# Two transformer blocks on one core: weight loads as contiguous blocks, and modulation tiles at a pace per kind of turn

## Chip, cores and metric

One Trainium2 chip, one of its cores. The metric is the device time of one execution in microseconds; a profile is one execution recorded by the hardware profiler. The weights lie in HBM as f32; how the host arranges them before the launch is not part of the time.

## What is computed

`x`, 256 tokens of width 2048, goes through two blocks. The first joins attention (12 query heads, 4 key/value heads, with a context of 256 more tokens) with a Fourier mix; the second joins stick-breaking attention with a gated delta rule (16 heads each) and ends in a gated feed-forward part. All activations are small beside the weights: about 600 MB of weights pass through the core once.

```python
def first_block(x, c, ctx, c_ctx, w_ada, b_ada, norm_g, w_in, ...):
    silu_c = jax.nn.silu(c)
    shift, scale, gate = jnp.split(silu_c @ w_ada[l] + b_ada[l], 3, axis=-1)
    h = _modulate(_rmsnorm(xs, norm_g[l]), shift[:, None], scale[:, None])
    p = h @ w_l
    ...
    y_a = (attn * jax.nn.silu(z_a)) @ w_pa
    y_b = (_fourier_mix(u_b) * jax.nn.silu(z_b)) @ w_pb
    y = (g_a * y_a + g_b * y_b) @ w_o
    new_xs = xs + gate[:, None] * y
```

The second block takes six modulation vectors of 2048 elements, `silu(c_2) @ w_mod + b_mod`, with `w_mod` of 2048 x 12288. These, and the gate of the first block (the last third of `w_ada`), are products of one vector with a large matrix. They are called modulation below.

## The kernel before

**Turns.** The kernel is a list of 867 turns made by the class `Plan` (L148). A turn is one load of up to 128 x 1024 f32 (512 KB), that is eight weight tiles of 128 x 128, and their matmuls. A unit (L134) is one output tile of 128 features: 16 weight tiles in two turns of eight, for most. In the merge of the first block the units run `ga`, `gb` (gates, 8 + 8 tiles), `pa` (6 + 6) and `pb` (4), so a cycle for one n is seven turns and 48 tiles. `build` (L192) writes the order: turns 0 and 1 `v`, 2 to 49 `q` and `za` of 12 heads in turn, 50 to 65 `ub` and `zb`, 66 to 177 `ga`, `gb`, `pa`, `pb`, 178 to 209 `out1`; then the second block, with `pairs` (turns in which two units share a load), the long stage of stick and delta heads in periods of 14 turns, `pa2`, `ga2`, `gb2`, `pb2`, `out2`, and the feed-forward units `wg`, `wu`, `wd`. Accumulating banks of PSUM come from a ring of two, 7 and 6, in the stages that matter here: a unit can begin only when the unit two before it has been evicted (`claim` waits for the label `taken`).

**A turn on the engines.** ACT copies the f32 weights from `raw` to `whi`, rounded (function `hi`); DVE subtracts, `wlo` = `raw` - `whi`; TensorE (PE) multiplies `whi` with the upper and lower halves of the activations (512 columns) and `wlo` with the upper half (256 columns). Each engine runs one instruction stream in a fixed order. In iteration t ACT makes `hi` of turn t + 3 and then evicts ended units (`taken`, `p_x`, `p_y` and the like); DVE joins ended units, does the modulation tiles of turn t + 1, then `lo` of turn t + 2, then the rest.

**Loads.** `LOADS` (L472 to L500) lists them all in one order: a turn's weights, then the modulation tiles that the plan put on that turn. They go into seven buffers RAW in rotation. SP issues load r only when load r - 7 has been released (L504 ff.), by `lo` of its turn or by the modulation tile's own multiply. `src["w1"]`, `src["w_proj"]` and so on are laid out by unit: for each of 128 partitions a row of 16 tiles (8 KB; 22.5 KB for `w_down`), of which a turn takes 4 KB or less. `w_ada` and `w_mod` are plain matrices with rows of 8 and 48 KB, of which a modulation tile takes 4 KB. A turn of `pairs` takes two pieces of 2 KB for each partition.

**Modulation.** Seven sections of 32 tiles (16 in the depth, two halves). A tile is one DVE instruction, `acc` = `raw` * c + `acc` (`mod_tile`, L1555). When a section's tiles are done PE sums `acc` over the partitions by 16 small matmuls and DVE and ACT turn the result into `mod`, `shift` and so on. `place_mods` (L302) decides where tiles go: each turn has a rate, credit is added up, and every time it reaches one a tile is put on that turn. A section's sum follows its last tile, put off past some busy turns, and the three turns after a sum get no tile. The sum's `acc` must be free before the next section's first tile. The rate is 0.58 for `q`, `za` (0.2 for the first two heads), `ub`, `zb`, `ga`, `gb`, `pa` and `pb` (0 for the last `pa` and `pb`), 0.5 for `out1` up to its twelfth unit, 0.16 in the stick and delta stage and 0.5 after it.

Of the kernel before, what the change touches and what calls it, by code (L numbers as in the profile page):

```python
# [19 lines left out]
NR, NH, NL = 7, 5, 4  # L20
# [18 lines left out]
pool_zero pool_att pool_stick pool_delta  # L39
cols_in k1_in k1_rest k2_in xc_in0 xc_in1 xc_in2 xc_in3 xc_in4 kswap_in0 kswap_in1 qswap_in0 qswap_in1 xs_in0 xs_in1 xs_in2 spill_out h_in gc_out gcb_in  # L40
store0 store1 store2 store3 raw_in0 raw_in1 raw_in2 raw_in3 raw_in4 raw_in5 raw_in6""".split()


class Marks:


    def __init__(self, signals):
        self.signals, self.at, self.count, self.known = signals, {}, Counter(), False
# [9 lines left out]
    def on(self, *label):  # L58
        if not self.known:
            return None, 0  # L60
        name, value = self.at[label]
        return self.signals[name], value
# [77 lines left out]
class Turn:  # L140


    def __init__(self, t, source, tiles, shape=None, narrow=False):
        self.t, self.source, self.tiles, self.shape, self.narrow = t, source, tiles, shape, narrow
        self.cols = 512 if narrow else 128 * len(tiles)


class Plan:  # L148
# [18 lines left out]
    def single(self, rate, name, i, bank, rhs, weights, pieces, kt0=0, **more):  # L167
        u = Unit(name, i, bank, rhs, range(kt0, kt0 + sum(pieces)), **more)
        k = 0
        for p in pieces:  # L170
            self.turn(rate, weights[:, 128 * k:128 * (k + p)], [(u, kt0 + k + x) for x in range(p)])
            k += p
        self.finish(u)

    def pairs(self, rate, units, weights):
        for k in range(0, 16, 4):
            for i in range(0, len(units), 2):
                self.turn(rate, weights(i)[:, :, 128 * k:128 * k + 512].rearrange("u p c -> p u c"),
                          [(u, kt) for u in units[i:i + 2] for kt in range(k, k + 4)], shape=2)
        self.finish(*units)  # L180

    def base(self, name, i, t):
# [9 lines left out]
    def build(self):  # L192
        src, single = self.src, self.single
        w1, w2, wp = src["w1"], src["w2"], src["w_proj"]
        two = (8, 8)
        ring = itertools.cycle((7, 6))
        bank = lambda: next(ring)
        early = 0.58
        single(0, "v", 3, bank(), "both", w1[19], two, wide=True)
        for h in range(12):  # L200
            single(early if h > 1 else 0.2, "q", h, bank(), "x1", w1[h], two)
            single(early if h > 1 else 0.2, "za", h, bank(), "x1", w1[20 + h], two)
        for g in range(4):
            single(early, "ub", g, bank(), "x1", w1[32 + g], two)
            single(early, "zb", g, bank(), "x1", w1[36 + g], two)

        def gates(n):
            single(early, "ga", n, bank(), "x1", w1[40 + n], two)
            single(early, "gb", n, bank(), "x1", w1[56 + n], two)

        gates(0)
        gates(1)
        for n in range(16):
            single(early if n < 15 else 0, "pa", n, bank(), "w", wp[n, :, 0:1536], (6, 6))
            single(early if n < 15 else 0, "pb", n, bank(), "w", wp[n, :, 1536:2048], (4,), kt0=12)
            if n + 2 < 16:
                gates(n + 2)
        for n in range(16):
# [10 lines left out]
        rate = 0.16  # L229
# [60 lines left out]
        e = self.end("out1", 15)  # L290
# [36 lines left out]
def block_kernel(nc, src, out):  # L327
    es = ExitStack()
    marks = Marks({name: es.enter_context(nc.semaphore(name)) for name in SIGNALS})
    tell, lands, on = marks.tell, marks.lands, marks.on  # L330
    plan = Plan(src)
    TURNS, due, N = plan.turns, plan.due, len(plan.turns)
    E1, E2, DOWN0, LAST = (plan.end(*x) for x in (("out1", 15), ("out2", 15), ("wd0", 15), ("wd1", 15)))

# [58 lines left out]
    t = lambda name, k, n=256, dtype=F32: place(name, [128, n], dtype, at + int(1024 * k))  # L393
# [76 lines left out]

    LOADS = []

    def load(source, cols, label, shape=None):
        LOADS.append((source, cols, shape, label))
        return len(LOADS) - 1

    s_raw, kv_raw, w_raw, m_raw = {}, {}, {}, {}
# [16 lines left out]
    load_kv(8, 0)  # L494
    load_kv(8, 1)
    n_start = len(LOADS)
    for turn in TURNS:
        w_raw[turn.t] = load(turn.source, turn.cols, ("lo", 16 + turn.t), turn.shape)
        for k, m in enumerate(plan.mods.get(turn.t, ())):
            m_raw[turn.t, k] = load(m[4], 1024, ("m", *m[:1], *m[2:4]))  # L500
    raw = lambda r: RAW[r % NR]
    landed = lambda r: on("landed", r)

    def sp(e):  # L504
        e.dma_start(COLS[:, :], src["cols"]).then_inc(*lands("cols_in", "cols"))
        e.dma_start(K1[:, 0:256], src["k1"][:, 0:256]).then_inc(*lands("k1_in", "k1"))
        for i, kts in enumerate((slice(0, 2), slice(2, 6), slice(6, 10), slice(10, 14), slice(14, 16))):
            e.dma_start(XC[:, kts, :], src["xc"][:, kts, :]).then_inc(*lands(f"xc_in{i}", "xc", i))
        for r, (source, cols, shape, label) in enumerate(LOADS):
            if r >= NR:  # L510
                e.wait_ge(*on(*LOADS[r - NR][3]))
            o = raw(r)[:, 0:cols]
            if shape:
                o = o.rearrange("p (a b) -> p a b", a=shape)
            e.dma_start(o, source).then_inc(*lands(f"raw_in{r % NR}", "landed", r))
            if r == n_start - 1:
                e.dma_start(K1[:, 256:], src["k1"][:, 256:]).then_inc(*lands("k1_rest", "k1_rest"))
        for n in range(12, 16):
            e.wait_ge(*on("stored", n))
        e.wait_ge(*on("spilled"))  # L520
# [1715 lines left out]
def _lay_out(x):  # L2236

    perm = np.concatenate([np.arange(0, 32), np.arange(64, 96), np.arange(32, 64), np.arange(96, 128)])
    tiles = lambda w: np.ascontiguousarray(
        w.reshape(w.shape[0] // 128, 128, w.shape[1] // 128, 128).transpose(2, 1, 0, 3)).reshape(w.shape[1] // 128, 128, w.shape[0])  # L2240
    vec = lambda v: v.reshape(-1, 128).T
    w_in = x["w_in"][0]
    heads = w_in[:, :2048].reshape(2048, 16, 128)[:, :, perm].reshape(2048, 2048)
    d = {}
    t = tiles(heads)
    r = tiles(w_in[:, 2048:])
    d["w1"] = np.concatenate([t, r])
    d["w_proj"] = tiles(np.concatenate([x["w_proj_a"][0], x["w_proj_b"][0]]))
    d["w_out"] = tiles(x["w_out"][0])
    w2 = x["w_in_2"][0]  # L2250
    d["w2"] = tiles(np.concatenate([w2[:, :14336], w2[:, 14368:]], 1))
    d["w_ba"] = np.ascontiguousarray(w2[:, 14336:14368].reshape(16, 128, 32).transpose(1, 0, 2)).reshape(128, 512)
    for n, k in (("p_a", "p_a_2"), ("p_b", "p_b_2"), ("w_out2", "w_out_2"), ("w_gate", "w_gate_2"), ("w_up", "w_up_2"),
                 ("w_down", "w_down_2")):
        d[n] = tiles(x[k][0])
    d["a_log"], d["dt_bias"] = x["a_log_2"], x["dt_bias_2"]
    ada = x["w_ada"][0].reshape(16, 128, 6144)
    d["w_s"] = np.stack([ada[kt:kt + m, :, c:c + 128 * GROUPS[j][1]].transpose(1, 0, 2).reshape(128, 1024)
                         for j, sec, kt, m in _s_tiles() for c in (2048 * (1 - sec) + 128 * GROUPS[j][0],)])
    d["w_kv"] = np.zeros((len(_kv_tiles()), 128, 1024), np.float32)  # L2260
    for i, (u, m, k, n) in enumerate(_kv_tiles()):
        d["w_kv"][i, :, 0:128 * m * n] = d["w1"][12 + u:12 + u + m, :, 128 * k:128 * k + 128 * n].transpose(1, 0, 2).reshape(128, -1)
    d["w_ada"] = np.ascontiguousarray(x["w_ada"][0][:, 4096:])
    d["w_mod"] = x["w_mod_2"][0]
    fm = lambda a: a[0].reshape(256, 16, 128).transpose(2, 1, 0)
    d["xc"] = np.ascontiguousarray(np.concatenate([fm(x["x"]), fm(x["ctx"])], 2))
    cols = np.zeros((128, N_COLS), np.float32)

    def put(at, a):
        cols[:, at:at + a.shape[1]] = a  # L2270

    for at, n in ((C_C, "c"), (C_CC, "c_ctx"), (C_C2, "c_2"), (C_BADA, "b_ada"), (C_NG, "norm_g"), (C_FG, "final_g"),
                  (C_BMOD, "b_mod_2"), (C_N1, "norm1_w_2"), (C_N2, "norm2_w_2"), (C_QN, "q_norm_w_2"), (C_KN, "k_norm_w_2"),
                  (C_ON, "o_norm_w_2")):
        put(at, vec(x[n].reshape(-1)))
    put(C_QG, x["q_norm_g"].reshape(128, 1)[perm])
    put(C_KG, x["k_norm_g"].reshape(128, 1)[perm])
    put(C_CONV, x["conv_w_2"][0].reshape(4, 48, 128).transpose(2, 1, 0).reshape(128, 192))
    for q in range(4):
        cols[32 * q:32 * q + 2, C_SEL:C_SEL + 2] = np.eye(2)  # L2280
    cols[:, C_E32:C_E32 + 32] = np.tile(np.eye(32), (4, 1))
    cols[:, C_EPS], cols[:, C_E2] = EPS, EPS * EPS
    d["cols"] = cols
    d["k1"], d["k2"] = _constants()
    return d
# [16 lines left out]
```

## Time and profile before

| | us |
|---|---|
| median of 3 runs | 2801.92 (2800.24 to 2803.01) |
| profiled execution | 2796.57 |
| its span | 2794.7 |
| granted clock of TensorE, mean | 0.999 |
| PE busy | 2759.4 |
| DVE busy | 2048.6 |
| ACT busy | 1460.1 |

The page gives first the busy time of each engine over the span. Its part 2 cuts the span in 40 slices of 70 us; its part 6 lists DMA issues. Views of stretches count the same busy time between two moments. In a timeline an entry in brackets is the idle time of that engine before the instruction, and who released it. `ps` is a bank of PSUM, `raw` a buffer of a load. The ends of matmuls are modelled, so their starts are the firmer numbers.

### The profile page before, as it was taken

The numbers are of one execution on the slowest core, as the hardware profiler recorded it, in microseconds if no ns is written. First come the engines' busy times: TensorE is split into PE (matmuls) and PEld (weight loads), VectorE is DVE, ScalarE is ACT, GpSimd is POOL, SyncE is SP. The second block draws the span as 40 slices with busy tenths as digits, with TensorE's granted clock in tenths as the row PEclk, the third lists the DMA queues.
The fourth block names the chain that finished last, engine by engine and source line by source line (L and its number), as shares of the span: only waits on it lengthen the run. The fifth ranks groups of instructions, "written<-read, shape, count | busy, mean of one in ns | idle before, by whom it ended". The sixth has DMA issues, their size and how long they took to land.

```text
span 2794.7 us, 42931 instructions
## 1 busy us (share of the span) xinstructions
PE 2759.4 (99%) x16354; PEld 2384.1 (85%) x16354; DVE 2048.6 (73%) x3589; ACT 1460.1 (52%) x2414; POOL 379.5 (14%) x958
## 2 busy tenths in 40 slices
PE   7999999999999999999999999999999999999999
PEld 4778888888888888888888888888888888888888
DVE  4468878888987788888888877778976555555554
ACT  3465544445566666666666444545454443344443
POOL 0014300000002344434343320000000000000000
PEclk9999999999999999999999999999999999999999
DMA  9946668888955455555555678888856555555564
GB/s 359 349 160 217 221 216 284 294 304 307 308 167 203 163 176 177 180 172 177 176 182 178 219 235 271 295 290 286 276 179 225 185 186 190 192 186 193 183 198 142
DMA packets 183582, 621.84 MB, mean 223 GB/s; under 512 B 20288, under 2 KB 28752, under 8 KB 182736
## 3 DMA queue, kind: packets, MB, share of 16 engines
q1 hardware_dynamic: 173360, 605.62, 63.8%
q10 hardware_dynamic: 10016, 13.47, 1.5%
q8 instruction: 130, 2.13, 0.3%
q14 instruction: 76, 0.62, 0.1%
HBM read 612.70 MB, written 4.21 MB: 221 GB/s over the span
## 4 chain that ended last, share of the span: by engine, by line
PE 82%; DVE 7%; ACT 4%; POOL 3%; DMA 2%; issue 2%; ACTq 0%; SPq 0%; DVEq 0%
PE ps L96 81%; DVE wlo L111 2%; POOL small L111 2%; DMA raw<-in_w 1%; POOL small L114 1%; DVE acc L117 1%; PE ps L99 1%; ACT whi L102 1%; DVE c_y L117 1%; ACT sb_l L102 1%; DMA raw<-in_w_s 0%; ACT L105 0%; DMA xc<-in_xc 0%; ACT sb_z L102 0%; DMA q_sw<-q_g 0%
## 5 line engine op out<-in xcount | busy, mean ns | idle before, releaser
L96 PE MATMUL ps<-act,whi 128*128 128x512 f32 (+1 forms) x6560 | 1657.8, 392 | 6.8 <-DVE p_x L111 5.8
L96 PEld LDWEIGHTS ps<-act,whi 128*128 128x128 f32 (+1 forms) x6560 | 1176.0, 188 | 224.0 <-issue 8.0
L111 DVE TENSOR_TENSOR wlo<-raw,whi 128x1024 fp32r<-128x1024 f32 (+3 forms) x883 | 1039.2, 1186 | 19.5 <-ACT whi L102 15.1
L102 ACT ACTIVATE whi<-raw 128x1024 fp32r<-128x1024 f32 (+3 forms) x883 | 897.1, 1028 | 260.2 <-PE ps L96 103.0
L96 PE MATMUL ps<-act,wlo 128*128 128x256 f32 (+2 forms) x6416 | 972.3, 290 | 0.0
L96 PEld LDWEIGHTS ps<-act,wlo 128*128 128x128 f32 (+1 forms) x6416 | 868.7, 190 | 56.2 <-issue 9.2
L117 DVE SCALAR_TENSOR_TENSOR acc<-raw,c_act,acc 128x1024 f32<-128x1024 f32 x210 | 268.3, 1278 | 0.0
L114 POOL TENSOR_SCALAR small<-small 128x2 f32<-128x2 f32 (+3 forms) x316 | 138.7, 439 | 950.1 <-DVE small L114 820.2
L111 POOL TENSOR_TENSOR small<-small 128x2 f32<-128x2 f32 (+1 forms) x460 | 166.5, 362 | 345.0 <-ACT u_u L102 310.8
L111 DVE TENSOR_TENSOR w_u<-w_u,ps 128x256 f32<-128x256 f32 x44 | 18.4, 421 | 99.3 <-ACT w_u L102 99.3
L111 DVE TENSOR_TENSOR w_g<-w_g,ps 128x256 f32<-128x256 f32 x44 | 18.4, 421 | 93.4 <-ACT w_g L102 93.4
L117 DVE SCALAR_TENSOR_TENSOR h_res<-ps,mod,h_res 128x256 f32<-128x256 f32 x64 | 30.9, 483 | 68.3 <-PE ps L96 67.2
L102 ACT ACTIVATE w_u<-ps 128x256 f32<-128x256 f32 x44 | 16.8, 384 | 118.8 <-PE ps L96 118.8
L102 ACT ACTIVATE w_g<-ps 128x256 f32<-128x256 f32 x44 | 16.7, 384 | 118.7 <-PE ps L96 118.7
L111 POOL TENSOR_TENSOR small<-small,small 128x4 f32<-128x4 f32 (+1 forms) x160 | 69.8, 436 | 13.1
L96 PE MATMUL ps<-m_act,whi 128*128 128x512 f32 x256 | 64.4, 393 | 0.4 <-DVE m_act L117 0.4
L96 PEld LDWEIGHTS ps<-m_act,whi 128*128 128x128 f32 x256 | 46.0, 189 | 9.0 <-DVE m_act L117 0.8
L117 DVE SCALAR_TENSOR_TENSOR d_o<-ps,mod,h_res 128x256 f32<-128x256 f32 x16 | 7.7, 483 | 58.4 <-PE ps L96 58.4
L111 DVE TENSOR_TENSOR i_x<-i_x,ps 128x128 f32<-128x128 f32 x96 | 27.2, 284 | 31.2 <-PE ps L96 31.0
L96 PE MATMUL ps<-ff_act,whi 128*128 128x512 f32 x192 | 49.4, 392 | 0.0
L102 ACT ACTIVATE x_p<-ps 128x256 f32<-128x256 f32 x48 | 18.4, 384 | 57.0 <-PE ps L96 41.4
L117 DVE SCALAR_TENSOR_TENSOR c_y<-x_p,cols,c_y 128x256 f32<-128x256 f32 x96 | 45.9, 478 | 2.3
(328 smaller groups left out, 2299.7 us busy)
## 6 DMA issues: line engine op xcount, KB each, us to landing
raw<-in_w SPq DMA_DIRECT2D x418, 512.0 KB, 4.7
raw<-in_w_mod SPq DMA_DIRECT2D x192, 512.0 KB, 5.3
raw<-in_w_gate SPq DMA_DIRECT2D x88, 512.0 KB, 4.4
raw<-in_w_up SPq DMA_DIRECT2D x88, 512.0 KB, 4.1
raw<-in_w_s SPq DMA_DIRECT2D x64, 512.0 KB, 6.9
raw<-in_w_out SPq DMA_DIRECT2D x64, 512.0 KB, 5.8
raw<-in_w_down SPq DMA_DIRECT2D x64, 448.0 KB, 4.4
raw<-in_w_ada SPq DMA_DIRECT2D x32, 512.0 KB, 5.0
```

The lines of the kernel that those rows point to most:

```text
L96: return self.e.matmul(*args, **more)
L99: return self.e.transpose(*args)
L102: return self.e.activation(*args, **more)
L111: return self.e.tensor_tensor(*args)
L114: return self.e.tensor_scalar(*args)
L117: return self.e.scalar_tensor_tensor(*args, **more)
```

## The change

Two things. First, the host writes all turns' weights end to end into one array `w_turns`, and all modulation tiles into `w_mods`, both in the order of the loads; each load reads one contiguous block, 128 partitions of 4 KB or less one behind the other. A turn of `pairs` reads one piece for a partition, not two. `Turn` loses its shape, and the plan in the kernel is built from arrays of zeros that only have the shapes. Bytes, number of loads, buffers and waits are the same. Second, the rates in the first block: `q`, `za` 0.66 (0.2 for the first two heads as before), `ub`, `zb` 0.8, `ga`, `gb` 0.5, `pa` 0.37, `pb` 0.25 (0 for the last, as before). All other rates stay. By the planner's rules this puts sums of sections at turns 54, 119, 194, 401, 487, 551 and 635, where they were at 62, 117, 172, 339, 468, 532 and 616. The tiles of turns 0 to 65, 66 to 174, 175 to 209 and 210 to 469 become 40, 47, 12 and 52, where they were 34, 63, 12 and 51.

```diff
-    def __init__(self, t, source, tiles, shape=None, narrow=False):
-        self.t, self.source, self.tiles, self.shape, self.narrow = t, source, tiles, shape, narrow
+    def __init__(self, t, weights, tiles, narrow=False):
+        self.t, self.weights, self.tiles, self.narrow = t, weights, tiles, narrow
...
-                self.turn(rate, weights(i)[:, :, 128 * k:128 * k + 512].rearrange("u p c -> p u c"),
-                          [(u, kt) for u in units[i:i + 2] for kt in range(k, k + 4)], shape=2)
+                self.turn(rate, np.concatenate([w[:, 128 * k:128 * k + 512] for w in weights(i)], 1),
+                          [(u, kt) for u in units[i:i + 2] for kt in range(k, k + 4)])
...
-        early = 0.58
...
-            single(early if h > 1 else 0.2, "q", h, bank(), "x1", w1[h], two)
-            single(early if h > 1 else 0.2, "za", h, bank(), "x1", w1[20 + h], two)
+            single(.66 if h > 1 else 0.2, "q", h, bank(), "x1", w1[h], two)
+            single(.66 if h > 1 else 0.2, "za", h, bank(), "x1", w1[20 + h], two)
...
-            single(early, "ub", g, bank(), "x1", w1[32 + g], two)
-            single(early, "zb", g, bank(), "x1", w1[36 + g], two)
+            single(.8, "ub", g, bank(), "x1", w1[32 + g], two)
+            single(.8, "zb", g, bank(), "x1", w1[36 + g], two)
...
-            single(early, "ga", n, bank(), "x1", w1[40 + n], two)
-            single(early, "gb", n, bank(), "x1", w1[56 + n], two)
+            single(.5, "ga", n, bank(), "x1", w1[40 + n], two)
+            single(.5, "gb", n, bank(), "x1", w1[56 + n], two)
...
-            single(early if n < 15 else 0, "pa", n, bank(), "w", wp[n, :, 0:1536], (6, 6))
-            single(early if n < 15 else 0, "pb", n, bank(), "w", wp[n, :, 1536:2048], (4,), kt0=12)
+            single(.37 if n < 15 else 0, "pa", n, bank(), "w", wp[n, :, 0:1536], (6, 6))
+            single(.25 if n < 15 else 0, "pb", n, bank(), "w", wp[n, :, 1536:2048], (4,), kt0=12)
...
+    at_turn = at_mod = 0
     for turn in TURNS:
-        w_raw[turn.t] = load(turn.source, turn.cols, ("lo", 16 + turn.t), turn.shape)
+        block = src["w_turns"][at_turn:at_turn + 128 * turn.cols].rearrange("(p c) -> p c", p=128)
+        at_turn += 128 * turn.cols
+        w_raw[turn.t] = load(block, turn.cols, ("lo", 16 + turn.t))
         for k, m in enumerate(plan.mods.get(turn.t, ())):
-            m_raw[turn.t, k] = load(m[4], 1024, ("m", *m[:1], *m[2:4]))
+            m_raw[turn.t, k] = load(src["w_mods"][at_mod], 1024, ("m", *m[:1], *m[2:4]))
+            at_mod += 1
```

## Rows read from the trace of the kernel before

**Rows 1.** Page, parts 1 and 6: busy time by engine; issues, KB each, us to landing.

```profile
PE 2759.4 (99%) x16354; PEld 2384.1 (85%) x16354; DVE 2048.6 (73%) x3589; ACT 1460.1 (52%) x2414; POOL 379.5 (14%) x958
...
raw<-in_w SPq DMA_DIRECT2D x418, 512.0 KB, 4.7
```

**Rows 2.** Busy us by stretch: PE, PEld, DVE, ACT, POOL; PEclk, DMA share, GB/s.

```profile
60.00:135.00 75.00, 74.86 (x575) 52.64 (x574) 31.41 (x82) 28.13 (x47) 0.00 (x0) 1.00 0.92 349
200.00:356.00 156.00, 156.00 (x861) 130.72 (x860) 131.27 (x230) 81.62 (x149) 57.65 (x134) 1.00 0.66 218
356.00:420.00 64.00, 64.00 (x364) 54.95 (x363) 45.10 (x93) 26.69 (x44) 3.57 (x7) 1.00 0.66 216
...
440.00:690.00 250.00, 244.07 (x1404) 211.55 (x1403) 213.01 (x341) 122.03 (x204) 0.00 (x0) 1.00 0.87 301
690.00:780.00 90.00, 89.58 (x512) 78.44 (x512) 82.91 (x113) 51.96 (x79) 0.00 (x0) 1.00 0.90 296
840.00:1650.00 810.00, 803.97 (x4872) 707.07 (x4872) 662.75 (x1376) 508.41 (x936) 297.08 (x753) 1.00 0.55 184
```

**Rows 3.** Timeline of PE, stage pa/pb: start us, us, operation, count, [idle before <-releaser].

```profile
461.45 2.08 PE L96 MATMUL ps<-act,whi 128*128 128x512 f32 x8 [0.28 <-DVE p_x L111]
...
620.85 2.08 PE L96 MATMUL ps<-act,whi 128*128 128x512 f32 x8 [0.62 <-DVE p_x L111]
...
637.74 2.09 PE L96 MATMUL ps<-act,whi 128*128 128x512 f32 x8
...
653.19 1.09 PE L96 MATMUL ps<-act,whi 128*128 128x512 f32 x4
...
654.59 2.02 PE L96 MATMUL ps<-act,whi 128*128 128x512 f32 x8
...
671.37 2.02 PE L96 MATMUL ps<-act,whi 128*128 128x512 f32 x8
```

**Rows 4.** Waits from 440 to 700 us: us in total, times, longest us.

```profile
ACT whi L102 <- DMA raw<-in_w: 46.8, 31, 3.3
...
PE ps L96 <- DVE p_x L111: 5.8, 9, 1.3
```

**Rows 5.** Timeline of one cycle of the stage, 573 to 588.5 us.

```profile
574.26 1.22 DVE L111 TENSOR_TENSOR wlo<-raw,whi 128x1024 fp32r<-128x1024 f32 x1
...
575.73 1.28 DVE L117 SCALAR_TENSOR_TENSOR acc<-raw,c_act,acc 128x1024 f32<-128x1024 f32 x1
...
577.03 0.33 SPq L129 DMA_DIRECT2D raw<-in_w  x1
...
582.64 1.09 PE L96 MATMUL ps<-act,whi 128*128 128x512 f32 x4
...
583.59 1.06 ACT L102 ACTIVATE whi<-raw 128x1024 fp32r<-128x1024 f32 x1 [3.32 <-DMA raw<-in_w]
584.56 0.36 ACT L102 ACTIVATE p_x<-ps 128x256 f32<-128x256 f32 x1
584.96 0.42 DVE L111 TENSOR_TENSOR p_x<-p_x,ps 128x256 f32<-128x256 f32 x1 [2.55 <-ACT p_x L102]
...
585.52 2.08 PE L96 MATMUL ps<-act,whi 128*128 128x512 f32 x8 [1.32 <-DVE p_x L111]
```

**Rows 6.** Timeline around the section sum of turn 172, and PE behind it.

```profile
687.40 0.22 ACT L102 ACTIVATE shift<-mod 128x16 fp32r<-128x16 f32 x1 [2.50 <-DVE mod L111]
...
689.84 1.62 PE L96 MATMUL ps<-act,whi 128*128 128x512 f32 x6 [0.32 <-DVE p_x L111]
...
700.53 0.50 PE L96 MATMUL ps<-m_act,whi 128*128 128x512 f32 x1 [0.42 <-DVE m_act L117]
```

**Rows 7.** Waits of PE from 840 to 1650 us.

```profile
PE ps L96 <- DVE i_x L111: 4.0, 4, 1.9
```

**Rows 8.** Timeline of the q stage, DVE and PE, 200 to 356 us.

```profile
241.95 0.88 DVE L114 TENSOR_SCALAR prob<-prob,small 128x512 f32<-128x512 f32 x2
...
243.41 1.04 PE L99 MATMUL ps<-k,prob 128*128 128x128 f32 x8
```

More of the change, by code:

```diff
@@ L41 @@
 store0 store1 store2 store3 raw_in0 raw_in1 raw_in2 raw_in3 raw_in4 raw_in5 raw_in6""".split()
+SHAPES = {"w1": (72, 128, 2048), "w_proj": (16, 128, 2048), "w_out": (16, 128, 2048), "w2": (144, 128, 2048), "w_ba": (128, 512),
+          "p_a": (16, 128, 2048), "p_b": (16, 128, 2048), "w_out2": (16, 128, 2048), "w_gate": (44, 128, 2048), "w_up": (44, 128, 2048),
+          "w_down": (16, 128, 5632), "w_ada": (2048, 2048), "w_mod": (2048, 12288)}
 class Marks:
@@ L330, in block_kernel @@
     tell, lands, on = marks.tell, marks.lands, marks.on
-    plan = Plan(src)
+    plan = Plan({k: np.broadcast_to(np.float32(0), v) for k, v in SHAPES.items()})
     TURNS, due, N = plan.turns, plan.due, len(plan.turns)
@@ L471, in block_kernel, with load @@
     LOADS = []
-    def load(source, cols, label, shape=None):
-        LOADS.append((source, cols, shape, label))
+    def load(source, cols, label):
+        LOADS.append((source, cols, label))
         return len(LOADS) - 1
@@ L508, in sp @@
             e.dma_start(XC[:, kts, :], src["xc"][:, kts, :]).then_inc(*lands(f"xc_in{i}", "xc", i))
-        for r, (source, cols, shape, label) in enumerate(LOADS):
+        for r, (source, cols, label) in enumerate(LOADS):
             if r >= NR:
-                e.wait_ge(*on(*LOADS[r - NR][3]))
+                e.wait_ge(*on(*LOADS[r - NR][2]))
             o = raw(r)[:, 0:cols]
-            if shape:
-                o = o.rearrange("p (a b) -> p a b", a=shape)
             e.dma_start(o, source).then_inc(*lands(f"raw_in{r % NR}", "landed", r))
@@ L2264, in _lay_out @@
     d["w_mod"] = x["w_mod_2"][0]
+    plan = Plan(d)
+    d["w_turns"] = np.concatenate([np.ascontiguousarray(turn.weights).reshape(-1) for turn in plan.turns])
+    d["w_mods"] = np.stack([m[4] for turn in plan.turns for m in plan.mods.get(turn.t, ())])
+    for name, shape in SHAPES.items():
+        assert d.pop(name).shape == shape
     fm = lambda a: a[0].reshape(256, 16, 128).transpose(2, 1, 0)
```

## The prediction

> **What bounds the kernel now.** The page first: TensorE (PE) is busy for 99% of the span [rows 1]. A kernel like this can only gain what PE idles, so the next view was the busy time by stage [rows 2]: between 200 and 420 us PE has no gap at all, between 440 and 690 us it lacks 5.9 of 250 us, between 840 and 1650 us 6.0 of 810 us. The undisturbed pace shows in PE's starts: the seven turns of a cycle ga, ga, gb, gb, pa, pa, pb (48 weight tiles) go from 637.74 to 671.37 us in two cycles, 16.8 us each [rows 3]. From 461.45 to 620.85 us there are nine cycles in 159.40 us. Nine undisturbed ones are 151.2, and one of the nine holds the section sum of turn 117, 1.2 us of PE work that stays: 7.0 us of stall. The start at 461.45 is itself late (0.28 of idle time drawn in its row, about 0.4 by the gap, since a matmul's modelled end is drawn late in front of a gap), and the cycle from 620.85 to 637.74 adds 0.1: 7.5 us.
>
> Who holds PE there? The list of waits says PE waits for DVE's `p_x`, nine times, at most 1.3 us; but ACT waits 46.8 us, 31 times, for a weight load [rows 4]. One cycle in order of time shows the link [rows 5]. DVE ends the modulation tile `acc` of turn 129 at 577.01; at 577.03 SP issues the load of turn 134, which had waited for just that buffer (seven buffers, in order). The load lands 6.5 us later; ACT, which takes its work in order and has stood idle for 3.32 us, copies `whi` at 583.59, and only behind that, at 584.56, evicts pa's bank; DVE's join `p_x` follows at 584.96, and PE, which needs the bank for the next ga, starts at 585.52 and not at 582.64 + 1.40 = 584.04 (a pb turn takes 1.40, from 653.19 to 654.59 in [rows 3]): a stall of 1.48 us. So the stage is bound by buffers: a cycle brings seven turn loads, three of them of short turns, and four modulation tiles, and the short turns use up buffers faster than DVE gives them back.
>
> **Part 1: the pace in pa, pb, ga, gb (turns 66 to 174).** A cycle's credit goes from 7 x 0.58 = 4.06 to 4 x 0.5 + 2 x 0.37 + 0.25 = 2.99 modulation tiles. One tile less is 1.2 us less of DVE in 16.8, 0.5 MB less in about 5.2 MB, and one buffer less passed through the ring of seven. Counting loads back through the plan, the first ga load of each cycle from turn 113 on has a modulation tile as its seventh predecessor before, and never after: the load of the example then waits for `lo` of turn 129, from 574.26 for 1.22 us [rows 5], so it is issued at least 1.5 us earlier and lands by 582.0. That covers its 1.48 us, and the longest wait drawn in [rows 4] is this one's 1.3. What is late next is DVE's `lo` behind the remaining tile; between 637.74 and 671.37, where the old kernel's tiles fall on other turns of the cycle, nothing waits already. I take 6.8 of the 7.5 us, leaving 0.7 for the cycle after the sum of turn 117 (now 119), which DVE's small operations disturb; bounds 4.0 and 7.5.
>
> **Part 2: the sum of M_MOD+0.** It moves from turn 172 (pa of n = 15) to turn 194, in out1. Its sixteen matmuls are PE work in either place. At the old place DVE does the sum's small operations before its next `lo`, ACT stands 2.50 us for `mod`, and PE is then held at turns 175 and 179 (start 689.84 and 700.53, with idle of 0.32 and 0.42 drawn [rows 6]; some 1.3 together against the undisturbed pace, as above). In out1 turns are a full 2.79 us, DVE is busy 82.9 of 90 us [rows 2]; but the three turns behind a sum carry no modulation tile, which pays the 2.5 us back. Gain 1.3 at most, 1.2 taken, new cost 0.4: -0.8, bounds -1.3 and +1.3 (the same stall again, doubled by out1's denser DVE). The other early sum moves from 62 to 54, in ub/zb, where PE never waits: nothing.
>
> **Part 3: the stick and delta stage, 840 to 1650 us.** Its pace of 0.16 is unchanged, but since sections end elsewhere the tiles fall on other turns. PE waits there for DVE's `i_x`, 4.0 us in four waits [rows 7]: an `acc` and a `lo` stand right before `i_x` in DVE's order. That is where a tile's turn, counted modulo the fourteen turns of a head, is 11 or 12: four tiles in the old plan (turns 264, 277, 333, 389), five in the new (250, 306, 362, 375, 418). Three of the four waits come to 0.7 each (4.0 less 1.9, by three), so one collision more would be +0.7; not each collides, and the 1.9 may fall away or come again: +0.3 taken, bounds -1.5 and +1.5.
>
> **Part 4: q, za, ub and zb (200 to 420 us).** Tiles move here: turns 0 to 65 get 40 instead of 34. PE is busy all of 220 us, DVE 131.3 of 156 and 45.1 of 64 [rows 2]. Six tiles of 1.2 us fit into that room on average. The tight place is DVE's `prob`, which must end before the matmul that reads it: at 241.95 for 0.88 us, and the matmul at 243.41 [rows 8], so 0.6 us of slack. This is one of the heads in which two turns in a row carry a tile ahead of it, and PE did not wait. A pace of 0.66 never gives three in a row; 0.8 gives four in ub and zb, but there only the last two heads' attention is left. +0.3 taken, bounds 0 and +3. The loads here run at 218 GB/s, so the extra traffic has room.
>
> **Part 5: the layout.** Same bytes, same 512 KB issues, the same waits. Before, a partition's piece was 4 KB out of a row of 8, 22.5 or 48 KB (2 KB twice for pairs of units); now the 128 pieces lie end to end. No stage of before shows that for these loads, but the start does for its contiguous `in_w_s`: 349 GB/s at a busy share of 0.92, or 379 per full share, against 301 at 0.87, or 346, in the pa/pb stage [rows 2]. That 9% would take, off a landing of 4.7 us [rows 1], at most 0.4 us. It can only help where a load lands late, which is the 7.5 us of part 1 again; the ACT waits elsewhere are covered by PE having work. So 0 beyond part 1, bounds -2 and 0.
> [...]
>
> **Sum.** -6.8 - 0.8 + 0.3 + 0.3 + 0 = -7.0 us. The profiled execution took 2796.57 (span 2794.7), so it would take 2789.6; the median of the runs, 2801.92, is 5.35 above it, and I put the same 7.0 against it: 2794.9, a gain of 0.25%.
>
> **Rivals.**
> *Stalls stay.* The load of a ga turn is late because the ring is in order and short turns go through it fast, and one tile less in a cycle only shifts which load is late. For it: the old stall is not one size, with a modulation tile as predecessor each time: 1.3 at 585.52, 0.1 in the cycle from 620.85 on [rows 3, 5]. Against: those late cycles show that the same ring can run free. It leaves half or more: 2801.92 - 3 = about 2799. Chance 0.22.
> *The layout counts everywhere.* Landings are shorter by the 9% and all of part 1's stalls go, 7.5, the 1.3 of part 2, and 3 of the 6.0 us that PE lacks from 840 to 1650 us [rows 2]: about 12, so 2790. For it: the rates per share; against: ACT's waits for loads outside part 1's stage are hidden. Chance 0.12.
> *Slower: DVE misses `prob`.* In the q stage six tiles more mean up to eleven heads in which one more tile of 1.2 us sits ahead of `prob`, against a slack of 0.6 us [rows 8]. If PE waits 1.2 us in each, that is 13 us: 2801.92 + 13.2 - 7.0 = 2808. It decides once the slack is under the tile in more than half of the heads. Against: two tiles in a row already happen, without a PE gap. Chance 0.06.
> *Delta stage takes the gain back.* Five or more collisions at up to 1.9 us (the longest in [rows 7]) instead of 0.7 add 6: about 2801. Chance 0.05.
> The forecast has 0.55.
>
> **Range and chances.** What a measurement can tell from no change is 0.2%, 5.6 us, so faster means under 2796.3. The forecast's own range, from its bounds, is 2790 to 2799.5, and part of it, 0.15 of the 0.55, lies above that. Faster: 0.40 + 0.12 from the layout + 0.06 of the first rival, where it leaves only a third of the stalls: 0.58. Same: 0.15 + 0.16 + 0.05 = 0.36. Slower: 0.06. The range for 8 in 10 runs from 2788 to 2801.
>
> **What would show it.** Right: ga/0 turns start every 16.8 us between 440 and 690 us; ACT's waits for loads there fall well below 46.8 us; PE's waits for `p_x` are nearly gone; median landing of `raw` loads about as before; PE's busy share unchanged in 200 to 420 us; a sum in out1 with no PE gap over 0.5 us. Wrong: PE waits for `prob` in the q stage; nine waits for `p_x` still there with landings of 6 us; landings shorter by more than 0.5 us with gains outside 440 to 700 us; more than six PE waits for `i_x`.

## The result, and the profile after

The changed kernel takes 2782.88 us (median, 2781.97 to 2783.93) against 2801.57: 18.7 us less, a ratio of 0.9933 (95% interval 0.9917 to 0.9949). The forecast was 2794.9 with a range from 2788 to 2801. The direction was right, the size was 2.7 times too small, and the time lies below the range. (The 2801.57 is the median of four executions, the three of the first table and one more of 2801.21.)

The profiled execution took 2783.39 us, span 2781.6. That is 13.2 less than the profiled execution before, and the remaining 5.5 us of the 18.7 are no part of it: the timed executions of the kernel before were 5.0 us slower than its profiled one, those of the changed kernel are 0.5 faster than theirs. Measured once more, beside the kernel before, the changed kernel was 14.8 us faster, so part of the 5 us is the draw of the first four executions. There are two questions, where 13 us went in the traces, and what the 5 us were.

From the page of the changed kernel (parts 1 and 6; the issues are now `w_turns` and `w_mods`), against [rows 1]:

```profile
PE 2756.1 (99%) x16354; PEld 2381.8 (86%) x16354; DVE 2048.7 (74%) x3589; ACT 1456.4 (52%) x2414; POOL 377.9 (14%) x958
...
raw<-in_w_turns SPq DMA_DIRECT2D x754, 512.0 KB, 4.3
raw<-in_w_mods SPq DMA_DIRECT2D x224, 512.0 KB, 4.3
```

Busy time by stretch of the changed kernel, the same columns and stretches as [rows 2]:

```profile
60.00:135.00 75.00, 74.27 (x574) 52.81 (x573) 31.34 (x81) 27.97 (x48) 0.00 (x0) 1.00 0.91 347
...
200.00:356.00 156.00, 156.00 (x863) 130.69 (x862) 136.50 (x235) 82.66 (x150) 59.93 (x138) 1.00 0.71 229
356.00:420.00 64.00, 64.00 (x361) 54.94 (x360) 49.03 (x97) 27.40 (x46) 1.59 (x3) 1.00 0.78 252
...
440.00:690.00 250.00, 249.05 (x1434) 217.54 (x1433) 201.46 (x306) 126.71 (x208) 0.00 (x0) 1.00 0.82 278
690.00:780.00 90.00, 90.00 (x528) 78.55 (x526) 80.81 (x141) 52.71 (x83) 0.00 (x0) 1.00 0.80 274
...
840.00:1650.00 810.00, 807.78 (x4892) 710.03 (x4891) 667.20 (x1378) 508.84 (x931) 294.87 (x753) 1.00 0.59 185
```

Two stages changed. From 440 to 690 us PE lacks 1 us, not 5.9, with DVE 11.6 us less busy. From 840 to 1650 it lacks 2.2, not 6.0, though nothing was meant to change there. The q, za, ub and zb stages carry six more tiles (DVE 5.2 and 3.9 us busier) and PE still has no gap.

The waits of the changed kernel from 440 to 700 us, against [rows 4]; PE has one wait left and none for `p_x`:

```profile
ACT whi L107 <- DMA raw<-in_w_turns: 4.1, 5, 1.4
...
PE ps L101 <- DVE m_act L122: 1.0, 1, 1.0
```

And the same turns as in [rows 5], in the changed kernel (turn 134's load is the SP row):

```profile
567.39 1.22 DVE L116 TENSOR_TENSOR wlo<-raw,whi 128x1024 fp32r<-128x1024 f32 x1
...
568.64 1.53 SPq L134 DMA_DIRECT2D raw<-in_w_turns  x2
...
574.68 1.06 ACT L107 ACTIVATE whi<-raw 128x1024 fp32r<-128x1024 f32 x1 [0.85 <-DMA raw<-in_w_turns]
...
576.19 1.09 PE L101 MATMUL ps<-act,whi 128*128 128x512 f32 x4
...
576.80 0.42 DVE L116 TENSOR_TENSOR p_x<-p_x,ps 128x256 f32<-128x256 f32 x1 [2.02 <-ACT p_x L107]
...
577.59 2.02 PE L101 MATMUL ps<-act,whi 128*128 128x512 f32 x8
```

The load is issued at 568.64, right behind `lo` of turn 129 (567.39 + 1.22), and ends 6.0 us later. ACT waits 0.85 us for it where it waited 3.32, and this is before pb's first matmul, not after it. PE goes from 576.19 to 577.59, the undisturbed 1.40.

To see all stages at once I took from each trace the moments at which turns end (the last `wlo` matmul of each) and their differences, in us. A section's sum is 1.2 us of PE work; the stages are cut so that each holds the same number of sums in every column. The columns that are neither "before" nor "after" are kernels of the experiments below.

| turns | before | before again | layout alone | rates alone | after | old places | fixed places |
|---|---|---|---|---|---|---|---|
| to the end of turn 0 | 151.34 | 150.31 | 150.48 | 153.31 | 152.26 | 152.59 | 151.34 |
| 1 to 19 | 82.66 | 80.05 | 79.81 | 82.29 | 79.65 | 79.45 | 79.91 |
| 20 to 65 | 180.74 | 180.74 | 180.74 | 180.73 | 180.73 | 180.73 | 180.73 |
| 66 to 154 | 226.06 | 227.69 | 219.87 | 218.27 | 218.27 | 218.27 | 218.27 |
| 155 to 209 | 145.01 | 145.79 | 144.97 | 144.96 | 144.96 | 144.95 | 144.96 |
| 210 to 299 | 325.66 | 327.20 | 325.61 | 322.32 | 322.30 | 325.65 | 320.92 |
| 300 to 866 | 1679.89 | 1679.61 | 1679.60 | 1680.11 | 1680.08 | 1680.76 | 1677.69 |

Before to after: +0.9, -3.0, 0, -7.8, 0, -3.4, +0.2, in all -13.1. "Rates alone" and "after" have the same order of work and agree to 0.03 us from turn 20 on. Between the two profiles of before the differences lie in turns 0 to 19, in 66 to 209, at turns 243 and 244 (1.5 us, a lowered clock, see below), and 0.3 us from turn 300 on.

### The profile page after: what moved, and what is told of

The parts are those of the page before. It is cut to its first block, busy times and chain, and to the rows that moved or that the text cites. A ratio compares the mean times of both kernels' runs of the same rounds, so it can differ in the third digit from the quotient of the medians.

```text
span 2781.6 us, 42932 instructions
## 1 busy us (share of the span) xinstructions
PE 2756.1 (99%) x16354; PEld 2381.8 (86%) x16354; DVE 2048.7 (74%) x3589; ACT 1456.4 (52%) x2414; POOL 377.9 (14%) x958
## 4 chain that ended last, share of the span: by engine, by line
PE 86%; DVE 4%; ACT 3%; POOL 3%; issue 1%; DMA 1%; ACTq 0%; SPq 0%; DVEq 0%
PE ps L101 85%; POOL small L116 2%; DVE wlo L116 1%; POOL small L119 1%; DMA raw<-in_w_s 1%; PE ps L104 1%; DVE c_y L122 1%; ACT whi L107 1%; ACT sb_l L107 1%; ACT L110 0%; DMA xc<-in_xc 0%; DVE acc L122 0%; ACT sb_z L107 0%; DVE i_t L116 0%; ACTq L134 0%
## 5 line engine op out<-in xcount | busy, mean ns | idle before, releaser
L107 ACT ACTIVATE w_u<-ps 128x256 f32<-128x256 f32 x44 | 16.8, 384 | 120.8 <-PE ps L101 120.8
L116 POOL TENSOR_TENSOR small<-small,small 128x4 f32<-128x4 f32 (+1 forms) x160 | 74.8, 467 | 13.1
```

The costliest lines, as they stand in the source:

```text
L107: return self.e.activation(*args, **more)
L116: return self.e.tensor_tensor(*args)
```

## Experiments

The experiments ran in four groups, each with the kernel before measured beside it: 2798.23 us for the first (halves alone, both kernels again), 2800.75 for the second (one kind of block, full turns, first change of places), 2799.57 for the third (six buffers, fixed places) and 2800.6 for the last (old places, layout again). These medians differ by up to 2.5 us. A kernel of one group is therefore compared with a kernel of another by how far each lies below its own kernel before.

### Each half of the change alone

The layout alone (after's loads, before's rates):

```diff
-            single(.37 if n < 15 else 0, "pa", n, bank(), "w", wp[n, :, 0:1536], (6, 6))
+            single(early if n < 15 else 0, "pa", n, bank(), "w", wp[n, :, 0:1536], (6, 6))
...
```

> The contiguous blocks alone; all rates as before (0.58). Theory A (the rates carry the gain: one tile less in a cycle frees a buffer of the ring in time, and the layout does nothing by itself): time as before, 2801 us, within 3; nine waits of TensorE for p_x between 440 and 690 us, about 6 us in all, as before. Theory B (the layout carries it: contiguous loads land sooner, 4.3 us after their issue at the median and not 4.7 to 5.3, and the late ga loads become punctual): 2785 to 2790 us, fewer than four such waits. If both parts matter: 2790 to 2797.

Measured: 2786.7 us (2786.2 to 2788.1), ratio 0.9958 (0.9946 to 0.9971): 11.5 less. Its waits from 440 to 700 us:

```profile
ACT whi L107 <- DMA raw<-in_w_turns: 34.8, 30, 2.9
...
PE ps L101 <- DVE p_x L116: 1.5, 2, 1.2
```

The rates alone (before's loads, after's rates):

> The new rates alone; loads read from rows as before. Theory A (the rates carry the gain): 2783 to 2787 us, no wait for p_x between 440 and 690 us, though loads land 4.7 us after their issue as before. Theory B (the layout carries it): 2796 to 2801 us, with waits for late loads still there. The executed order of all instructions is that of the changed kernel, so any stall that is here and not there belongs to the layout.

Measured: 2784.67 us (2781.6 to 2787.1), ratio 0.9947 (0.9934 to 0.9961): 13.6 less. There is no wait of PE for `p_x`, and ACT's wait is

```profile
ACT whi L102 <- DMA raw<-in_w: 15.2, 21, 1.9
```

The changed kernel once more, in the same group:

> The changed kernel once more, on the same chip as the others: 2783 us. Theory of luck at the start (TensorE's stall of 2.4 us at 197 us of the kernel before, with its half clock behind it, falls away only by chance): this run may show the half clock again, and 3 us more. Theory that the order of tiles did it: no lowered clock between 190 and 210 us here either.

Measured: 2783.4 us (2782.6 to 2784.7), 14.8 less; its stages are those of the column "after" to 0.1 us, and there was no lowered clock between 190 and 210 us.

So 11.5 and 13.6 make 14.8 together. Both parts remove largely the same stalls. In the stage of short turns the layout alone takes away 6.2 of the 7.8 us, the rates alone all of it. Both pure theories fell, each being right for its own half: A said 2801 for the layout, B said 2796 or more for the rates. The table adds what only the rates do: 3.3 us between turns 210 and 299, the same in "rates alone" and "after", and nothing of it in "layout alone".

### The 5 us of the timed executions

> The kernel before, unchanged, profiled once more: the profiled execution shown of it took 2796.6 us, its timed ones 2801 to 2803. If the 5 us between them are stalls that change from execution to execution (late loads), this profile shows more than 7.5 us of stall between 440 and 690 us, or a second stretch of lowered granted clock. If they belong to something outside the span, the span is again 2794.7 and its stalls are the same.

Measured: 2798.96 us (2795.6 to 2801.6 in eleven executions), 0.7 us from the 2798.23 of the kernel before beside it; the profiled one took 2796.5 with a span of 2794.7. The waits of this profile from 440 to 700 us, against [rows 4]:

```profile
ACT whi L102 <- DMA raw<-in_w: 51.6, 33, 3.3
...
PE ps L96 <- DVE p_x L111: 8.4, 10, 1.8
```

The span equals the first one's by chance: turns 66 to 209 take 2.4 us more, turns 210 to 299 1.5 more, and turns 0 to 19 3.6 less. The stalls change from execution to execution, by several us. In every execution whose span is on record the time is 1.8 to 1.9 us above it, so nothing outside the span explains the 5 us.

Not all of it is late loads. The 1.5 us lie at turns 243 and 244, and there the second thing that the expectation named shows, a stretch of lowered granted clock. First the window (columns of [rows 2]), then PE's row, of this profile:

```profile
907.00:911.00 4.00, 4.00 (x16) 3.52 (x17) 3.96 (x8) 2.06 (x3) 0.00 (x0) 0.57 0.34 104
...
906.85 0.49 PE L96 MATMUL ps<-i_x,l_t 128*128 128x128 f32 x2 [1.95 <-DVE i_x L111]
```

The first profile of before has the same wait at the same turn, and a clock of 1.00 behind it:

```profile
907.00:911.00 4.00, 2.91 (x18) 2.62 (x19) 3.93 (x10) 3.31 (x5) 0.00 (x0) 1.00 0.18 58
...
908.09 0.49 PE L96 MATMUL ps<-i_x,l_t 128*128 128x128 f32 x2 [1.94 <-DVE i_x L111]
```

The mean granted clock of each timed execution is on record to three digits. Of the 56 executions of the kernel before that were measured beside the experiments, the 11 at 0.999 took 2797.5 us in the mean, the 39 at 0.998 2799.9 and the 6 at 0.997 2801.9. All nine of the changed kernel stand at 0.999, and so do all ten of the layout alone. So the spread of the kernel before goes with its granted clock. Whether the lowered clock makes the time, or late loads make PE idle and both follow, no run separates, and a timed execution can't be split into its stages. One more run shows what a shorter ring does to the spread.

### A buffer less

```diff
-NR, NH, NL = 7, 5, 4
+NR, NH, NL = 6, 5, 4
```

> The changed kernel with six buffers in the ring of loads instead of seven. Theory that the ring bounded the stage of short turns: a load is issued about one turn later (2.1 to 2.8 us); the spare time of the changed kernel there is about 1 us, so stalls of 1 to 2 us come back in most of the 15 cycles, 15 to 25 us in all, and the stages of full turns (200 to 420 us) lose little: about 2800 to 2808 us. Theory that loads have time to spare with the new pace and only DVE's work counts: within 3 us of 2783.

Measured: 2794.89 us (2788.6 to 2799.9), ratio 0.9983 (0.9974 to 0.9992): 4.7 us below its kernel before where the changed kernel is 14.8 below, so 10.1 slower than that. Its profiled execution was the fastest of the eleven, 2788.57, and lost against the changed kernel's 3.2 us in the start, 0.7 between turns 66 and 154, 1.1 between 300 and 469. ACT and PE from 440 to 700 us:

```profile
ACT whi L107 <- DMA raw<-in_w_turns: 34.4, 29, 2.3
...
PE ps L101 <- DVE p_x L116: 0.3, 1, 0.3
```

The 15 to 25 us that I expected in that stage are not there in the profile; in this execution at least, the ring of seven with the new pace had more to spare than the 1 us I had read. Neither theory's time came out. But the eleven executions spread over 11 us, where five of the changed kernel spread over 2, with the same layout and the same order; the other ten are 1.4 to 11.3 us slower than the profiled one. Here too the clock goes along: five executions at 0.999 took 2788.6 to 2794.5 us, four at 0.997 took 2795.6 to 2799.9. The kernel before spreads over 9 us (2794.3 to 2803.7, seventeen executions), full turns over 9 (eleven), tiles in blocks 7 (seven), and, with five each, rates alone 5, the layout alone 2 and turns in blocks 1. The changed kernel with old places, told below, has seven buffers and the new pace and still spreads over 5. So the spread fits late loads with the lowered clock behind them as the source of the 5 us; it isn't proved.

### Whose rows

Only the modulation tiles in blocks:

```diff
-            m_raw[turn.t, k] = load(m[4], 1024, ("m", *m[:1], *m[2:4]))
+            m_raw[turn.t, k] = load(src["w_mods"][at_mod], 1024, ("m", *m[:1], *m[2:4]))
+            at_mod += 1
```

> Only the modulation tiles are contiguous blocks; turns are read from rows of 8 KB and 22.5 KB, rates as before. The modulation tiles are 63 of the 172 loads between turns 66 and 175 and came from rows 48 KB apart. If these far rows are what made loads late: 2787 us, as with the whole layout. If the gain goes by bytes, about a third of 11.5: 2794. If only the turns' rows matter: 2798.

Measured: 2794.22 us (2791.9 to 2798.7), ratio 0.9975 (0.9964 to 0.9986).

Only the turns in blocks:

> The counterpart: only the turns' weights are contiguous, modulation tiles are read from rows 48 KB apart, rates as before. If the far rows made loads late: 2798 us, as before. By bytes, two thirds of 11.5: 2790. If only the turns matter: 2787.

Measured: 2791.47 us (2790.6 to 2791.7), ratio 0.9963 (0.995 to 0.9975). Against the kernel before of this group the tiles' rows give 6.5 us and the turns' rows 9.3, roughly by bytes; the two add to more than the 11.5 of the whole layout. In turns 66 to 154 they take 223.6 and 222.1 us, which is 2.5 and 4.0 of the 7.8 us of stall, and there they just add up to the layout's 6.2. The loads issued between 440 and 690 us say what blocks change. The kernel before (median us from issue to landing in the last column), then the layout alone:

```profile
raw<-in_w_mod SPq DMA_DIRECT2D x56, 512.0 KB, 5.9
raw<-in_w SPq DMA_DIRECT2D x53, 512.0 KB, 6.0
```

```profile
raw<-in_w_turns SPq DMA_DIRECT2D x60, 512.0 KB, 5.2
raw<-in_w_mods SPq DMA_DIRECT2D x57, 512.0 KB, 5.5
```

Tiles land 0.4 us sooner and turns 0.8, at the same pace of tiles; the second profiles of both kernels have 6.2 and 6.1 before, 5.6 and 5.5 after, which makes 0.6 for either. In a stage that misses by up to 1.5 us in each of ten cycles this is most of what was missing. A block doesn't shorten just its own landing: with only the tiles in blocks it is the turns that land sooner (5.7), the tiles take 6.1. All blocks changed at once the length of the rows, the arrays and the places in HBM; no run here tells these apart.

### Number of tiles or their place in the cycle

```diff
-            single(early, "ga", n, bank(), "x1", w1[40 + n], two)
-            single(early, "gb", n, bank(), "x1", w1[56 + n], two)
+            single(1.0, "ga", n, bank(), "x1", w1[40 + n], two)
+            single(1.0, "gb", n, bank(), "x1", w1[56 + n], two)
...
-            single(early if n < 15 else 0, "pa", n, bank(), "w", wp[n, :, 0:1536], (6, 6))
-            single(early if n < 15 else 0, "pb", n, bank(), "w", wp[n, :, 1536:2048], (4,), kt0=12)
+            single(0, "pa", n, bank(), "w", wp[n, :, 0:1536], (6, 6))
+            single(0, "pb", n, bank(), "w", wp[n, :, 1536:2048], (4,), kt0=12)
```

> Old layout, and as many modulation tiles in a cycle as before (4 against 4.06), but each on one of the four full turns (ga, ga, gb, gb at rate 1, pa and pb at 0): the short turns carry none. Theory that a cycle is short of DVE and buffers by its count of tiles: the stalls between turns 66 and 175 stay, 7 us or more, and the time is 2797 or worse, since four tiles in a row push the lo of later turns back. Theory that the place of the tiles matters and not their number: the stalls shrink by more than half, about 2791.

Measured: 2798.12 us (2792.5 to 2801.8), ratio 0.9991 (0.9982 to 1.0). Turns 66 to 154 take 223.2 us: 4.9 of stall against 7.8 and 9.4 in the two profiles of before, and 0 with three tiles in a cycle. Neither theory has it: the stalls shrank by a third to a half, and the time hardly moved. From 440 to 700 us:

```profile
ACT whi L102 <- DMA raw<-in_w: 61.6, 38, 3.1
...
PE ps L96 <- DVE p_x L111: 2.7, 5, 0.9
PE ps L96 <- DVE m_act L117: 1.0, 1, 1.0
PE ps L96 <- DVE wlo L111: 0.6, 2, 0.4
```

The place gives back a third to a half; the rest goes with three tiles in a cycle instead of four, which the changed rates also put on other turns. What it gained in this stage it lost later: its tiles also fall on other turns of the delta stage, which takes 4.9 us more between turns 224 and 470 than in the first profile of before.

### The stick and delta stage

Layout alone, and with the tiles of this stage on the changed kernel's turns:

```diff
                     while credit < 1 or t < gap:
+                        if t == 211:
+                            credit = 0.66
                         credit += self.rates[t]
```

> The layout alone (2786.7 us, 11.5 under the kernel before), and one thing more: the planner's credit is set to 0.66 at turn 211, which puts the modulation tiles of the first stick and delta heads on the turns 225, 231, 237, 243, 250, 256, ... of the changed kernel and not on 227, 233, 239, 246, 252, 258, .... All rates are as before, and the same numbers of tiles lie ahead of it. Theory that the new turns of those tiles are what the rates gained beyond the layout: turns 224 to 300 take 3.1 to 3.4 us less, and the time is 2783.5. Theory that it is the section sum's new place or the lighter out1 stage ahead: 2786.7 as the layout alone, with a wait of 1.9 us for i_x near 908 us.

Measured: 2786.04 us (2784.6 to 2787.5), ratio 0.9944 (0.9932 to 0.9957). Turns 210 to 299 take 322.25 us, 3.4 less than in the layout alone and the changed kernel's number, as the first theory had it. The bare median is only 0.7 us under that of the layout alone, but it lies 14.7 us below its own kernel before, the layout alone 11.5: 3.2 us, what the first theory gave. Later tiles of this run fall on worse turns than in the layout alone (turns 300 to 469 take 1.6 us more), and the profile of this run has 1.8 us more in turns 1 to 19.

The counterpart is the changed kernel with the old turns for the tiles of this stage, beside the layout alone:

```diff
+                        if t == 211:
+                            credit = 0.30
```

> The changed kernel whole, with one thing put back: credit set to 0.30 at turn 211, so that the modulation tiles of the stick and delta stage lie on the turns of the kernel before again (227, 233, 239, 246, 252, 258, 264, 271, 277, ...). Theory that these places are a gain of their own beside the late loads: turns 211 to 300 take 3.2 us more (or 4.8, if the wait at turn 243 is long, as in two of the profiles), turns 301 to 470 nothing more, and the time is 2786 to 2788 us. Theory that they only show where late loads already disturbed the order: 2783.4 as the changed kernel.

> The layout alone once more, beside it and on the same chip. Theory that the late loads are gone with either part of the change: with the same places of tiles in the delta stage it now takes what the kernel with old places takes, within 1.5 us, 2786 to 2788. Theory that the rates have a gain of their own in the stage of short turns even with block loads: it is slower than that one by more than 1.5 us, the difference between turns 66 and 175.

Measured: 2788.95 us (2785.4 to 2790.6), ratio 0.9958 (0.9946 to 0.9971), and 2788.94 (2788.5 to 2791.0), ratio 0.9963 (0.9949 to 0.9977), both 1 us above what was expected and 11.7 below their kernel before. The changed kernel is 14.8 below its own, so the old places cost 3.2 us (5.5 by the bare medians, 2783.4 having been measured on another chip); in the traces it is 3.35 between turns 210 and 299 and 0.7 from 300 on. In the stage of short turns the layout alone is 2.7 us slower in this profile, but the medians are equal, so the rates' own gain there, with block loads, is not seen in the time.

The trace shows the way of it at turn 243, which takes 5.24 us with the old places and 4.06 in the changed kernel. With the old places, DVE has an `acc` at 880.42 ahead of the work for a head (timelines of DVE and ACT):

```profile
880.42 1.24 DVE L122 SCALAR_TENSOR_TENSOR acc<-raw,c_act,acc 128x1024 f32<-128x1024 f32 x1
```

```profile
883.75 0.38 ACT L107 ACTIVATE x_p<-ps 128x256 f32<-128x256 f32 x1 [1.15 <-DVE c_y L122]
...
896.99 0.56 DVE L122 SCALAR_TENSOR_TENSOR sb_a<-sb_z,sb_l 128x384 f32<-128x384 f32 x1 [2.67 <-ACT sb_l L107]
```

In the changed kernel, around the same turn (its turns end 0.8 us earlier up to here and 2.0 behind it), the tile stands where DVE has idle time behind it:

```profile
881.74 0.39 ACT L107 ACTIVATE x_p<-ps 128x256 f32<-128x256 f32 x1
...
891.10 1.28 DVE L122 SCALAR_TENSOR_TENSOR acc<-raw,c_act,acc 128x1024 f32<-128x1024 f32 x1
...
894.99 0.56 DVE L122 SCALAR_TENSOR_TENSOR sb_a<-sb_z,sb_l 128x384 f32<-128x384 f32 x1 [1.47 <-ACT sb_l L107]
```

ACT waits 1.15 us for DVE's `c_y` behind that tile, does its fixed work 1.15 us later, and hands the delay back to DVE at `sb_l` (2.67 of wait against 1.47), and DVE to PE by `i_x`. A modulation tile of 1.2 us on DVE costs PE its whole length there, though DVE has idle time before and behind it.

### A better version

```diff
-                        credit += self.rates[t]
+                        credit += self.rates[t] if not 223 <= t < 419 else 1.0 * (t > 223 and t % 14 in (6, 13))
```

> The changed kernel, with the modulation tiles of turns 223 to 418 put on fixed turns of each period of fourteen, those whose number modulo 14 is 6 or 13 (230, 237, 244, ...), in place of a pace of 0.16 that walks through all positions. Read from the traces: turns at position 11 lose 0.4 to 1.0 us when they carry a tile, those at 1, 2 and 9 some 0.2 to 0.4 behind them, 6 and 13 nothing. Theory that the position alone decides: turns 224 to 470 take 3.5 us less than in the changed kernel (2780 us). Rival: the tiles and sums that move past turn 470 for it (about five tiles, sums at 423, 496, 560, 644) cost elsewhere what this gains: 2783.

Measured: 2778.37 us, ratio 0.9921 (0.9908 to 0.9935), the fastest of all. Four of its five executions took 2778.0 to 2779.0 us; the fifth took 4200.0 at a mean granted clock of 0.604, has no part in the ratio, and nothing on record tells its cause. The median is 21.2 us below its kernel before, 6.4 more than the changed kernel's 14.8 (5.0 by the bare medians). In its trace turns 210 to 299 take 1.4 us less and 300 to 866 2.4 less, together 3.8 where 3.5 were expected; the rest of the 6.4 is not in the trace. PE's waits from 780 to 1650 us are down to these:

```profile
PE ps L101 <- DVE i_x L116: 0.8, 1, 0.8
PE ps L101 <- DVE p_m L116: 0.5, 1, 0.5
```

## Why the prediction was too small

**Part 1** (predicted -6.8): right in size and in its example. Turns 66 to 154 lost all 7.8 us of stall (0.3 more than the bound), ga/0 starts every 16.8 us but for the cycle with the sum, and the load of the example was issued behind `lo` of turn 129, as worked out. The rule about the seventh predecessor was stated too simply. By the plan it is ga's second turn that has a modulation tile there from turn 113 on (120, 127, 134 and so on), and up to turn 112 it is the first. And it isn't the whole cause: with full turns none but one of these loads has a modulation tile as its seventh predecessor from turn 77 on, and 4.9 us of stall stay.

**Part 2** (predicted -0.8): 0. The stall of 0.55 us at turn 175 is gone, but the one at turn 179 was not the sum's. It is there in the changed kernel too, without a sum near it, and longer than in [rows 6] (turn 179 takes 4.02 us, not 3.49, with turns of 2.79 beside it), which just eats the gain:

```profile
689.39 0.50 PE L101 MATMUL ps<-m_act,whi 128*128 128x512 f32 x1 [0.95 <-DVE m_act L122]
```

I had put down to the sum what stood behind it in time. The sum at turn 194 costs its 1.2 us of PE work and no more, as said.

**Part 3** (predicted +0.3): this is the step that failed in the traces; it gave -3.4 between turns 210 and 299. I took two positions, 11 and 12 of 14, as the bad ones and only counted tiles on them. Comparing turn by turn, a tile at 11 cost 0.4 to 1.0 us, one at 12 at most 0.2; of the four old tiles three stood at 11, of the five new ones one, so by cost the count pointed to a gain, not a loss. And the first heads, turns 224 to 254, have stalls of their own (0.72, 1.16 and 0.95 at turns 229, 243 and 252) which come from tiles on the same turn or up to four turns ahead; these I had left out, though they were the largest, the 1.9 of [rows 7] among them. Moving tiles is not neutral because their rate is unchanged. PE's waits from 840 to 1650 us in the changed kernel:

```profile
PE ps L101 <- DVE i_x L116: 1.0, 2, 0.8
PE ps L101 <- DVE p_m L116: 0.9, 1, 0.9
```

**Part 4** (predicted +0.3): 0. `prob` was never missed, and turns 20 to 65 agree to 0.01 us in all kernels. The -3.0 of turns 1 to 19 was in no part of the working. It is told in the last section.

**Part 5** (predicted 0 beyond part 1, bounds -2 and 0): right as it was put, since both parts together are only 1.3 us faster than the rates alone. What it hid is that the layout alone is worth 11.5. The share of busy time gave 0.4 us for a landing; 0.4 to 0.8 were measured in the stage that counts. The Trainium skill (DMA: Bandwidth & Descriptors, "Latency and other measured facts") lists row pitches of 512 KiB and more that slow copies between HBM tensors, and none below. Here loads of 512 KB from rows at pitches of 8 to 48 KB landed 0.4 to 0.8 us later than blocks, so the measurement goes beyond what the page states; its advice to lay tiles out contiguously held.

**The sum**: the working carried the profile's gain over to the median unchanged. The 5 us between the profiled and the timed executions of before were in front of me, and I wrote that I put "the same 7.0 against it". This is the second step that failed, and in the time it weighs more than part 3: the timed executions lost 5 us that the profiled one didn't, and the change took these away too. What they were stays open between late loads and the lowered clock; the later medians of the kernel before lie 1.7 to 4.2 us above its first profiled execution, not 5. With the 5 and part 3 as measured the sum would have been -7.0 - 5 - 3.7 = -16. Of the remaining 3, 2.1 are turns 0 to 19 in the profiles.

**The rivals**: "stalls stay" and both slower ones fell. "The layout counts everywhere" had the size nearest (2790) and the wrong reason: outside the stage of short turns it gained at most 0.3 us from turn 20 on. One of the prediction's signs of being wrong did come, landings over 0.5 us shorter (6.0 to 5.0 for turns between 440 and 690 us) with a gain outside 440 to 700 us; but that gain, turns 210 to 299, is there with the rates alone and not with the layout.

## What to carry to other kernels

When work is shifted by changing a pace, list the new place of every shifted piece in all later stages and look up what each place costs in the trace of before, turn by turn; the pieces that only move can weigh as much as those that leave. When timed executions are slower than the profiled one by more than they differ among themselves, profile once more and look at the granted clock of each execution and at rings without slack: a change that removes stalls may win more than the profile shows. Compare kernels of different groups through a common one measured beside each. And two remedies for one stall don't add: measure each alone before crediting either.

## What the runs showed of the hardware

Turns 1 to 19 come in two lengths, 79.5 to 80.1 us in nine of the fourteen profiles and 81.6 to 82.7 in five, with either set of rates. In the long ones the granted clock of TensorE fell to its lower level (1.2 GHz of 2.4) for a few us behind a wait of PE for `prob_t`. The kernel before, a window of busy time with the columns of [rows 2] and PE's row of the timeline, then the same of the changed kernel:

```profile
199.00:201.00 2.00, 2.00 (x7) 1.62 (x6) 1.90 (x2) 0.00 (x0) 0.00 (x0) 0.50 0.72 244
...
197.53 3.41 PE L96 MATMUL ps<-prob_t,v_tok 128*128 128x256 f32 x8 [2.44 <-ACT prob_t L102]
```

```profile
199.00:201.00 2.00, 2.00 (x14) 1.80 (x13) 1.98 (x4) 0.95 (x2) 0.00 (x0) 1.00 0.82 254
...
197.10 1.97 PE L101 MATMUL ps<-prob_t,v_tok 128*128 128x256 f32 x8 [1.55 <-ACT prob_t L107]
```

The eight matmuls take 3.41 us and not 1.97. In five profiles the clock fell here, with PE idle for 1.85, 1.99, 2.28, 2.44 and 2.44 us; in the other nine, with 1.35 to 1.96, it did not. The idle time itself goes back to a swap of `q_g` through the small transfers `q_sw` on ACT's queue, for which DVE waited 2.0 to 3.0 us with turns read from rows and 1.4 to 1.9 with blocks. So the fall is rarer with turns in blocks (one of nine profiles against four of five), but no run here was made to show it alone.

The second place is the wait for `i_x` at turn 243. Eight profiles, those without the changed kernel's places there, have PE idle for 1.94 to 1.97 us; in three of them (before again, turns in blocks, full turns) the clock fell behind it, in the other five it stayed. Turns 243 and 244 took 1.6 us longer with the fall. So the length of that one wait doesn't decide it. In the six profiles with the changed kernel's places or the fixed ones the wait is 0.78 to 0.80 us, and none shows the fall.
